# Neighbourhood attention by pairs of heads: 64-row scores, one instruction for bias, sign and extreme

**Trace summary.** One profiled execution on the slowest core, in us unless ns is written; L12 is line 12 of the kernel. 1 busy time (PEld: TensorE's weight loads), 2 busy tenths in 40 slices (PEclk: granted clock), 3 DMA queues, 4 the chain that ended last, 5 costly groups with the idle time before them and its releaser, 6 DMA issues. The chain is left out here.

```text
span 1749.6 us, 24506 instructions; the slowest of 8 cores (1713.7 to 1749.6 us)
## 1 busy us (share of the span) xinstructions
PE 1421.5 (81%) x9972; PEld 1274.7 (73%) x9972; DVE 760.2 (43%) x1453; ACT 528.6 (30%) x941; POOL 239.6 (14%) x233
## 2 busy tenths in 40 slices
PE   3599779995899757859479999996899847677978
PEld 2388669884677525539469999996899837457978
DVE  4631462113566475653464544454421170553421
ACT  3331131112344254224243333333421140333310
POOL 0300140000222020310220000000100041311100
PEclk9687869997999859989779999998999869797989
DMA  9721123215874265644313333324623034725984
GB/s 281 232 95 56 57 66 133 90 46 157 258 240 150 75 219 178 217 157 158 107 49 103 96 95 98 105 95 122 200 67 117 25 103 136 206 46 162 309 281 156
DMA packets 100128, 242.57 MB, mean 139 GB/s; under 512 B 10352, under 2 KB 57104, under 8 KB 98864
## 3 DMA queue, kind: packets, MB, share of 16 engines
q1 hardware_dynamic: 72272, 184.15, 34.1%
q10 hardware_dynamic: 21840, 33.03, 5.8%
q0 software_dynamic: 5904, 23.82, 3.5%
HBM read 207.14 MB, written 33.83 MB: 138 GB/s over the span
## 5 line engine op out<-in xcount | busy, mean ns | idle before, releaser
L886 PE MATMUL up_ps<-region,up_w_hi 128*128 128x388 f32 (+1 forms) x1408 | 266.9, 311 | 9.2 <-DVE up_w_lo L661 6.4
L886 PEld LDWEIGHTS up_ps<-region,up_w_hi 128*128 128x128 f32 x1408 | 212.9, 190 | 11.1 <-DVE up_w_lo L661 6.4
L744 DVE SCALAR_TENSOR_TENSOR up_conv<-up_ps,pcol,up_conv 128x387 f32<-128x387 f32 (+2 forms) x264 | 115.8, 480 | 194.7 <-ACT up_conv L629 193.1
L886 PE MATMUL up_ps<-region,up_w_lo 128*128 128x388 f32 x704 | 162.6, 313 | 0.0
L886 PE MATMUL down_ps<-region,down_w_hi 128*128 128x388 f32 x704 | 135.0, 314 | 19.2 <-DVE region L477 15.5
L629 ACT ACTIVATE up_conv<-up_ps,pcol 128x388 f32<-128x388 f32 (+2 forms) x132 | 69.9, 564 | 258.0 <-PE up_ps L886 258.0
L886 PEld LDWEIGHTS down_ps<-region,down_w_hi 128*128 128x128 f32 x704 | 107.0, 190 | 22.1 <-issue 14.5
L886 PEld LDWEIGHTS up_ps<-region,up_w_lo 128*128 128x128 f32 x704 | 108.8, 190 | 0.0
L886 PE MATMUL in_a_ps<-in_a_h_hi,in_a_w_hi 128*128 128x512 f32 (+1 forms) x328 | 82.5, 347 | 23.5 <-DVE in_a_w_lo L661 13.9
L886 PE MATMUL up_ps<-region,ring 128*128 128x130 f32 x704 | 81.7, 280 | 1.2 <-DVE region L695 1.2
L886 PEld LDWEIGHTS up_ps<-region,ring 128*128 128x128 f32 x704 | 81.5, 195 | 1.3 <-issue 1.3
(11 more groups left out here) (364 smaller groups left out, 2686.1 us busy)
## 6 DMA issues: line engine op xcount, KB each, us to landing
ring<-in_w_up SPq DMA_DIRECT2D x88, 512.0 KB, 5.0
ring<-in_w_dn SPq DMA_DIRECT2D x32, 704.0 KB, 5.3
gla_w_mod<-in_w_mod ACTq DMA_DIRECT2D x14, 1536.0 KB, 8.1
na_w_mod<-in_w_mod ACTq DMA_DIRECT2D x7, 1536.0 KB, 16.4
na_bias<-in_na_bias SPq DMA_DIRECT2D x8, 1280.0 KB, 17.2
w_mod<-in_w_mod SPq DMA_DIRECT2D x6, 1536.0 KB, 21.4
ring_in<-in_w_a SPq DMA_DIRECT2D x17, 512.0 KB, 3.6
ring<-in_w_o SPq DMA_DIRECT2D x16, 512.0 KB, 6.8
```

Source lines behind the costliest of these rows:

```text
L744: dve.scalar_tensor_tensor(cv[b % 4][:, to], src(ps[b % SLOTS]), tap_of(b, tap), cv[b % 4][:, to], ALU.mult, ALU.add)\
L886: m = pe.matmul(at(b, s, lo - lo % 2, hi - lo), w[:, k * P:(k + 1) * P], h[:, K, a:a + hi - lo], start=(K == 0 and n == 0), stop=(K == kt ...
```

**Old kernel.**

| what | value |
|---|---|
| median of 3 runs | 1756.41 us (1749.59 to 1757.99) |
| the profiled execution's own time | 1751.41 us |
| its span, slowest core (core 7) | 1749.6 us |
| spans of the 8 cores | 1713.7 to 1749.6 us |
| busy: TensorE, VectorE, ScalarE, GpSimd | 81%, 43%, 30%, 14% |
| attention stage on core 7 | about 413 to 597 us |
| 480 to 520 us of it: TensorE, VectorE, ScalarE busy | 36.73, 24.48, 17.71 us |
| the same stretch: granted TensorE clock, DMA share | 1.00, 0.71 |
| 413 to 446 us: TensorE busy, clock, DMA share | 11.94 us, 0.66, 0.88 |

**Reference program.**

```python
def neighbourhood_attention(q, k, v, k_ctx, v_ctx, rpb):
    ...
    s_lat = jnp.einsum('brqhd,brkhd->bhrqk', qg, kg).astype(jnp.float32) * scale + bias[None]
    s_ctx = jnp.einsum('brqhd,bchd->bhrqc', qg, k_ctx).astype(jnp.float32) * scale
    p_lat, p_ctx = joint_softmax([s_lat, s_ctx])
    o = (jnp.einsum('bhrqk,brkhd->brqhd', p_lat.astype(v.dtype), vg)
         + jnp.einsum('bhrqc,bchd->brqhd', p_ctx.astype(v.dtype), v_ctx))
```

**Change tried.** The neighbourhood attention gets a stage function of its own, and the shared one keeps the other attention. It goes by pairs (both heads of one tile). The scores contract over the 64 rows of a head, the two heads' matmuls in turn, each head into its own two-bank buffer. The k parts are no longer kept once per head with zeros; a split is one instruction for all 128 rows. The bias tile has 256 more columns for the context keys, set to zero once by GpSimd, and one instruction over all 896 (or 256) columns adds it, flips the sign and takes the minimum; the exponential has scale -1. The copy of the denominators moves from VectorE to ScalarE, the share of the probability copies goes from 4 and 3 blocks to 3 and 4, and the order of work on each engine is by pairs.

```diff
+def na_stage(nc, net, name):
+
+    GROUPS = NA_HEADS // 2
+    QT, KT = QTOK, TOK
+    HALF = P // 2
...
+        prob, pt = two("prob", [P, 896]), [sb(f"{name}_pt{r}", [P, 7 * P]) for r in range(4)]
+        mx, den = sb(f"{name}_mx", [P, 2]), sb(f"{name}_den", [P, 4, 2])
+        bias = two("bias", [P, 2, WIN_TILES, CTXN + NA_KEYS])
+        (q_hi, q_lo), (k_hi, k_lo) = ([two(f"{n}_{x}", shape, F32R) for x in ("hi", "lo")] for n, shape in (("q", [P, QT]), ("k", [P, KT])))
...
+        ps_s = [pb(f"{name}_ps_s{n}", [P, 1024]) for n in range(2)]
+        ps_p = pb(f"{name}_ps_p", [P, 1024])
+        ps_o = pb(f"{name}_ps_o", [P, 512])
+        ps_y = pb(f"{name}_ps_y", [P, 512])
...
+        values_at = {TILES * g - 2: g for g in range(1, GROUPS)}
+        V_GROUPS = [(t, min(t + 4, len(v_tiles))) for t in range(0, len(v_tiles), 4)]
+        SHARE = 3
+        N_LD, SPLITS = 3, 4
+        mods_at = lambda p: [p // 2] if 0 < p < PAIRS and p % 2 and p // 2 < MOD_NA else []
...
+        def splits(g):
+            r = g % 2
+            return [(k[r][:], k_hi[r][:], k_lo[r][:]), (q[r][:], q_hi[r][:], q_lo[r][:])]
...
+            @block.gpsimd
...
+                for r in range(2):
+                    pool.memset(bias[r][:, :, :, 0:CTXN], 0.0).then_inc(zeros, 1)
...
+                def score(p):
+                    r = group(p) % 2
+                    if tile(p) == 0:
+                        pe.wait_ge(parted, SPLITS * (group(p) + 1))
+                    if p:
+                        pe.wait_ge(probs, 2 * p)
+                    at = 0
+                    for run in key_runs(p):
+                        lo = run.start
+                        while lo < run.stop:
+                            n = min(run.stop - lo, 512 - at % 512)
+                            for j, (x, keys) in enumerate(((q_hi, k_hi), (q_lo, k_hi), (q_hi, k_lo))):
+                                for h in range(2):
+                                    m = pe.matmul(ps_s[h][:, at:at + n], x[r][halves[h], cols(p)], keys[r][halves[h], lo:lo + n],
+                                                  start=(j == 0), stop=(j == 2))
+                            lo, at = lo + n, at + n
+                    m.then_inc(scores, 1)
...
+                def transpose(u):
+                    if u:
+                        pe.wait_ge(pt_a, u)
+                        pe.wait_ge(pt_b, u)
+                    pe.wait_ge(probs, u + 1)
...
+                def output(p):
+                    r = group(p) % 2
+                    if p:
+                        pe.wait_ge(normed, p)
+                    if tile(p) == 0:
+                        pe.wait_ge(v_ev, len(V_GROUPS) * (group(p) + 1))
+                    pe.wait_ge(pt_a, 2 * p + 2)
+                    pe.wait_ge(pt_b, 2 * p + 2)
+                    pe.wait_ge(recip, 2 * p + 2)
...
+                values(0, 0)
+                for p in range(PAIRS + 2):
+                    if p < PAIRS:
+                        score(p)
+                    if 1 <= p <= PAIRS:
+                        transpose(2 * p - 2)
+                    for n in mods_at(p - 1):
+                        mod_turns(n)
+                    if p >= 2:
+                        output(p - 2)
+                    if 1 <= p <= PAIRS:
+                        transpose(2 * p - 1)
+                    if p in values_at:
+                        values(values_at[p], p)
+                    for n in mods_at(p):
+                        pe.wait_ge(v_ev, len(V_GROUPS) * (1 + sum(x <= p for x in values_at)))
+                        if n:
+                            pe.wait_ge(mod_added, n)
+                        pe.wait_ge(mod_in[n % MOD_SLOTS], 16 * (n // MOD_SLOTS + 1))
+                        mod_product(net, pe, mod_rows, w_mod[n % MOD_SLOTS]).then_inc(mod_product_s, 1)
...
+                def exponentials(u):
+                    act.wait_ge(maxed, u + 1)
+                    if u >= 2:
+                        act.wait_ge(trans, u - 1)
+                    if u >= 4:
+                        act.wait_ge(out_mm, u // 2 - 1)
+                    n = n_keys(u // 2)
+                    act.activation(prob[u % 2][:, 0:n], ps_s[u % 2][:, 0:n], ACT.Exp, scale=-1.0, bias=mx[:, u % 2:u % 2 + 1],
+                                   accum_out=den[:, u % 4, 0:1]).then_inc(probs, 1)
...
+                def copy_scale(p):
+                    act.wait_ge(out_mm, p + 1)
+                    if p:
+                        act.wait_ge(normed, p)
+                    act.activation(scale[:], ps_o[:, P:2 * P], ACT.Copy).then_inc(scaled, 1)
...
+                values(0)
+                for p in range(PAIRS + 2):
+                    if p < PAIRS:
+                        exponentials(2 * p)
+                    if 1 <= p <= PAIRS:
+                        copy_b(2 * p - 2)
+                    if p >= 2:
+                        copy_scale(p - 2)
+                    if p < PAIRS:
+                        exponentials(2 * p + 1)
+                    if 1 <= p <= PAIRS:
+                        copy_b(2 * p - 1)
+                    if p in values_at:
+                        values(values_at[p])
+                    for n in mods_at(p):
+                        act.wait_ge(mod_product_s, n + 1)
+                        if n >= 2:
+                            act.wait_ge(mod_turned, n - 1)
+                        act.activation(partial[n % 2][:], mod_rows, ACT.Copy).then_inc(mod_copied, 1)
...
+                def maximum(u):
+                    p, r, n = u // 2, group(u // 2) % 2, n_keys(u // 2)
+                    s = ps_s[u % 2][:, 0:n]
+                    dve.wait_ge(scores, p + 1)
+                    if u >= 2:
+                        dve.wait_ge(probs, u - 1)
+                    if lat(p):
+                        dve.wait_ge(bias_in[r], 32 * (group(p) // 2 + 1))
+                    dve.tensor_tensor_reduce(s, s, bias[r][:, u % 2, tile(p) % WIN_TILES, 0:n], -1.0, 3.0e38, ALU.add, ALU.min,
+                                             mx[:, u % 2:u % 2 + 1]).then_inc(maxed, 1)
...
+                def normalise(p):
+                    r = group(p) % 2
+                    if group(p) >= 2:
+                        dve.wait_ge(stored[r], 16 * (group(p) // 2))
+                    dve.wait_ge(scaled, p + 1)
+                    dve.tensor_tensor(yt[r][:, cols(p)], ps_o[:, 0:P], scale[:], ALU.mult).then_inc(normed, 1)
...
+                dve.wait_ge(zeros, 2)
+                for p in range(PAIRS + 2):
+                    if p < PAIRS:
+                        maximum(2 * p)
+                        maximum(2 * p + 1)
+                    if 1 <= p <= PAIRS:
+                        copy_a(2 * p - 2)
+                    for n in mods_at(p - 1):
+                        mod_sums(n)
+                    if p >= 2:
+                        normalise(p - 2)
+                    if 1 <= p <= PAIRS:
+                        copy_a(2 * p - 1)
+                dve.wait_ge(mod_added, MOD_NA)
...
-        attention_stage(nc, net, "na", False)
+        na_stage(nc, net, "na")
```

More of the change, by code:

```diff
@@ L1445, in _, with load, load_bias, load_first_mod @@
                     dve.wait_ge(mod_added, MODS)
+def na_stage(nc, net, name):
+    GROUPS = NA_HEADS // 2
+    QT, KT = QTOK, TOK
+    HALF = P // 2
+    q_d, k_d, y_d = net.proja_d, net.projn_d, net.y0_d
+    with ExitStack() as ctx:
+        sb, pb, sem = sbuf(nc, ctx), psum(nc, ctx), sems(nc, net, name)
+        two = lambda n, shape, dt=F32: [sb(f"{name}_{n}{r}", shape, dt) for r in range(2)]
+        q, k, vt = two("q", [P, QT]), two("k", [P, KT]), two("vt", [P, KT])
+        v_tiles = tiles_of(slice(0, TOK))
+        v = two("v", [P, len(v_tiles), P])
+        yt = two("yt", [P, QT])
+        scale = sb(f"{name}_scale", [P, P])
+        prob, pt = two("prob", [P, 896]), [sb(f"{name}_pt{r}", [P, 7 * P]) for r in range(4)]
+        mx, den = sb(f"{name}_mx", [P, 2]), sb(f"{name}_den", [P, 4, 2])
+        bias = two("bias", [P, 2, WIN_TILES, CTXN + NA_KEYS])
+        (q_hi, q_lo), (k_hi, k_lo) = ([two(f"{n}_{x}", shape, F32R) for x in ("hi", "lo")] for n, shape in (("q", [P, QT]), ("k", [P, KT])))
+        MOD_SLOTS = 3
+        w_mod = [sb(f"{name}_w_mod{r}", [P, KD, MOD_COLS]) for r in range(MOD_SLOTS)]
+        partial = [sb(f"{name}_partial{r}", [P, MOD_COLS]) for r in range(2)]
+        ps_s = [pb(f"{name}_ps_s{n}", [P, 1024]) for n in range(2)]
+        ps_p = pb(f"{name}_ps_p", [P, 1024])
+        ps_o = pb(f"{name}_ps_o", [P, 512])
+        ps_y = pb(f"{name}_ps_y", [P, 512])
+        mod_rows = ps_y[:, 0:MOD_COLS]
+        ld = [sem(f"ld{r}") for r in range(2)]
+        bias_in = [sem(f"bias_in{r}") for r in range(2)]
+        mod_in = [sem(f"mod_in{r}") for r in range(MOD_SLOTS)]
+        stored = [sem(f"stored{r}") for r in range(2)]
+        (mod_product_s, mod_copied, mod_turned, mod_added, first_hi, parted, v_tr, v_ev, scores, zeros, maxed, probs, trans, pt_a, pt_b,
```

(163 more changed lines are left out.)

**Forecast.** TensorE, 92% busy in the attention stage, was not taken as the only bound. Two groups lose 1.8 us, the last gains 1, the start gains 3, half lost to a wait: about 1 us gained, 1757 us, 80% range 1742 to 1774.

**Effect.** The kernel now needs 1.8% more time.

The changed kernel took 1788.86 us (median of 4 runs), the kernel before 1755.31 us (4 runs): the ratio is 1.0184, 95% interval 1.0137 to 1.0230, so it is slower than before by 1.4 to 2.3%, about 32 us (0.0184 x 1755).

The account below looks back on a forecast made before the run.

Parts of the forecast that it names:

- the two scans take 2.9 us and the second exponential ends near 4.75 us: Attention stage, from the scores' end: two scans 2.9 us; second exponential, also behind two copies, ends near 4.75 us.
- 6.3 us had been put: Attention stage, pair without modulation product: second exponential near 4.75 us, then scores to their visible end 1.55 us, 6.3 us.
- A whole group had been put at 41.0 us: Attention stage, group of heads: four latent pairs 28.1 us less 1, two context pairs 13.9: 41.0 us, against 40.1.
- 6.3 and 7.7 us put down: Latent pairs: 6.3 us; every second pair 7.7, with seven transposes (0.93) and modulation product (1.47) ahead of next scores.
- the prediction of 1757 us: Whole kernel: 1757 us, no change, about 1 us gained; faster 0.18, same 0.48, slower 0.34.
- The start of the stage had been put at a gain of 1.5 us: Start: 3 us of splitting and zeroing gained, half of it going to the wait for the first modulation weights.
- two 64-row halves run at once: Score matmuls on TensorE: two heads' 64-row halves overlap, saving 1.1 us per latent pair.
- The prediction's other side: Score matmuls: row halves do not overlap, 16 latent pairs pay 1.1 us again, end near 1773 us; slower given 0.34.
- charged this to the order by pairs: Attention stage: one pair fills both score buffers, so its scores wait for both previous exponentials; 41.0 us a group against 40.1.

**Why the prediction was wrong.**

**The measured outcome and its cause.** The change made the kernel slower by about 32 us (1755.31 to 1788.86 us, ratio 1.0184), nearly all in the attention stage, where a group of heads takes 47.8 us instead of 40.1. The main cause is a wait that both kernels have: an exponential may not overwrite one of four denominator slots before the output product of two pairs ago has read it. With eight slots and nothing else changed, the new kernel took 1752.3 us, the same as before (0.9995), 33 us of it gained by the ratios. With eight slots in the old kernel the time stayed at 1751.4 us (1.0010). So the wait is free in the old order, where TensorE, 92% busy, goes on with another unit's scores while the exponential waits, and it is what sets the time in the order by pairs, where the next scores need both exponentials.

**The step that failed.** The prediction said that from the scores' end the two scans take 2.9 us and the second exponential ends near 4.75 us. This let the first exponential run right behind the first scan. The diff's `act.wait_ge(out_mm, u // 2 - 1)` holds it until the output product is done, 3.1 us after the scores (502.66 + 0.39 against 499.95). Behind it come, each waiting for the last, the exponential (1.01 us), ScalarE's copy (0.59), the odd transposes (0.96) and the second exponential (1.01 and its read-out); the next scores start 7.11 us after the last ones were ready and take 1.55 us. That makes 8.66 us for a pair without modulation product, where 6.3 us had been put. A whole group had been put at 41.0 us, 27.1 for the latent pairs and 13.9 for the context pairs; it took 47.8 us, 31.0 and 16.8.

**The rest of the sum, with that wait gone.** With eight slots a pair took 6.80 us without the modulation product, and 6.70 us in one that had it, against 6.3 and 7.7 us put down: the product runs while the second exponential does, and had been charged in full. The sums were near each other, 13.5 and 14.0 us for two pairs. A group took 40.3 us against 41.0, by misses that cancel in part: the four latent pairs took 25.1 us where 27.1 had been put, the two context pairs 15.2 where 13.9 had. The kernel without the wait took 1752.3 us, where the prediction of 1757 us had left the wait out. The start of the stage had been put at a gain of 1.5 us; from the first transposes of values to the first exponential it gained 0.6 us (10.4 us before, 9.8 us after, mean of the cores).

**The row halves.** It was expected that two 64-row halves run at once. They do: nine matmuls for each of two heads went in 1.44 us, where one head's nine had 1.12 us of columns. The Trainium skill, "TensorE: Matmul & The Clock Gate", in its part on packing small matmuls by rows and columns, says that matmuls on different row groups overlap; this trace agrees. With eight slots, a kernel in which every score matmul contracts over all 128 rows took 1773.2 us, 20.7 us more. The prediction's other side, 16 latent pairs that pay 1.1 us again and an end near 1773 us, gives the time of this kernel, but in the changed kernel the halves overlapped, so its loss didn't come about that way.

**Where the expected gain went.** The halves are worth 20.7 us, and in the changed kernel, with the wait in place, putting VectorE's separate instructions back for the joint one cost about 11 us more (9.4 us in the stage). Yet the kernel with eight slots only equals the one before. The prediction had charged this to the order by pairs, whose scores wait for both exponentials of the pair before: 41.0 us a group against 40.1. The 40.3 us measured with eight slots fit that, but no run measures the price of the order by itself, and the lower granted clock of that kernel (mean 0.93 from 480 to 580 us on one core, 1.00 before) may take a share.

**What was ruled out.** The granted clock fell in parts of the stage, to 0.91 in four of the five stretches of 20 us from 480 to 580 us, where it had been 1.00 before. It isn't the main cause: pairs that ran at 1.00 took 8.66 us with four slots and 6.70 and 6.80 us with eight. Over those five stretches both kernels had the same mean on the same core, 0.93, and the stage took 155.7 us in place of 186.2. With matmuls that nothing reads added in TensorE's waits the clock was held at 1.00, and the stage took 199.9 us, though these matmuls probably lengthened the chain themselves. What the clock costs by itself, above all from 440 to 460 us (0.67 against 1.00 with eight slots), stays open. VectorE's scans in a row aren't either: no exponential of the changed kernel waited for a scan, and with the separate instructions put back, which makes VectorE's work longer, the kernel took 1795.1 us, about 11 us more, so the joint instruction helps.

**What to carry to other kernels.**

When work is regrouped, walk the new chain by every wait in the code, those on small tiles (a denominator, a maximum) too: a reuse wait that cost nothing when results were needed two units later can become the first link of a serial chain. Before forecasting, ask of each wait of the first operation in the loop which instruction releases it and where that one stands in the other engine's order. Where such a wait is for a tile of a few columns, more slots are a cheap thing to try: here four more took off 33 us in one order, and nothing in the other.

**What the runs showed of the hardware.**

Matmuls of different row halves overlapped even when the program didn't have them in turn: with three of the first head written ahead of three of the second, the records still start in pairs of the same operands, one of each head, and the eighteen took 1.44 us to the next transposes, as in turn. The Trainium skill, "TensorE: Matmul & The Clock Gate", says in the same part on packing that matmuls start and end strictly in program order. By that the second head's first matmul could not start ahead of the first head's third. These records show otherwise, and VectorE's scan began 1.56 us after the first matmul (503.05 to 504.61) against 1.55 us in turn, so the measurement decides. It rests on the matmuls reaching TensorE in the order of the kernel's text, which the trace doesn't show.

The granted clock fell although TensorE was never idle for long. In the changed kernel its longest idle stretch from 460 to 620 us on one core was 1.82 us, and the mean clock was 0.90 or 0.91 in seven of these eight stretches of 20 us; in the kernel before, with 1.23 us at most, it was 1.00 in all seven from 460 to 600 us on the same core.
